# Order of the weight sums and place of the first bias load in a fused decoder layer on eight cores

## The chip, the cores and the metric

The kernel runs on all 8 cores of one Trainium2 chip. Each core works on 2048 of the 16384 tokens, with a halo of 128 tokens ahead of its own; no core waits for another. The metric is the device time of the slowest core in microseconds. Before the change it is 1209.76 us, the median of 3 runs (1209.59 to 1210.09).

## The reference

One decoder layer on x of (2, 8192, 1024) float32, in four parts:

```
x = x + 0.5 * swiglu(rms_norm(x, g1), Wg1, Wu1, Wd1)      # FFN 1, width 2816
h = rms_norm(x, g); z = h @ w_in                          # 1024 -> 2304: q k v | u B C
attn = sliding_window_sink_attention(q, k, v, sinks, rel_table)   # window 128, blocks of 128
conv = B * causal_conv3(C * u)
x = x + concat(rms_norm(attn), rms_norm(conv)) @ w_out
x = x + 0.5 * swiglu(rms_norm(x, g2), Wg2, Wu2, Wd2)      # FFN 2
out = rms_norm(x, gf)      # swiglu(h) = (silu(h @ Wg) * (h @ Wu)) @ Wd
```

The attention adds a bias table by relative distance and a mask to the scores before the softmax. The kernel takes both as inputs, `biasT` and `maskT`, 1 MB each.

## The kernel before

**Layout.** Activations are kept transposed: features on the partitions, tokens along the row. A core runs two stages of 1024 tokens (st 0 and st 1). A stage is FFN 1, the mixer (attention and convolution), and FFN 2; its tokens are two columns of 512 (t = 0, 1). The halo is carried only through FFN 1 of stage 0 (`has_halo`), with the small products of `halo_gu` (L710) and `down_halo` (L912).

**Products.** The FFN matmuls use a 2x2 block scheme with 7 products instead of 8 (Strassen in Winograd's form). For it each weight tile w (slots 0 to 3 of a [128, 7, 512] buffer, bf16) gets three sums, and one sum that replaces slot 2. They are computed on VectorE by `w_add` (L380):

```
sum 4 = w2 + w3      sum 5 = sum4 - w0      sum 6 = w1 - sum5      w3 ("s3"): slot 2 = w0 - w2
```

Sum 5 reads sum 4, and sum 6 reads sum 5; s3 reads neither. The table `PROD` gives the slot that each product reads: P1 slot 0, P2 slot 1, P5 slot 4, P6 slot 5, P3 slot 6, P7 slot 2 (after s3), P4 slot 3. A product of one weight tile with a 512-token column is 4 matmuls in the gate and up part, and 11 in the down part (over three tiles of 4, 4 and 3 chunks).

**Gate and up.** `ffn` runs over 11 pairs of weight tiles (ng for gate, nu for up). `pair` (a function of `ffn`) issues the products of one pair on TensorE: P1 of ng and nu, (halo), P5, P6 of ng, P5, P6 of nu, P2, P7, P4, P3. In a lead of kind `split` (FFN 2 of stage 0 and both FFNs of stage 1), P1 and P2 of pairs 1 and 2 come earlier (`part1`), pair 0 is computed plainly (L601), and pairs 1 and 2 then run P5 ng, P5 nu, P6 ng, P6 nu, and so on. FFN 1 of stage 0 has the lead `plain`: pairs 0 and 1 are computed plainly, and pair 2 is the first with sums.

**Down.** Three blocks dp = 0, 1, 2 of three tiles each go through `dprod` (L891) in the order P1, P2, P5, P6, P3, P7, P4; `xadd` (L721) adds each result from PSUM to x on VectorE. The columns left over are done by `plain_jg` (L835).

**Queues that set the order.** Each engine executes in program order. VectorE work that is not urgent goes into a Python list `bg` by `later(tag, fn)`; `drain(k)` puts the k oldest entries into VectorE's program, and `need(tag)` puts in everything up to the last entry with that tag. `ahead(j)` queues the sums of pair j while pair j-1 runs; `dsums(dp)` queues those of a down block. All sums of tile n have the tag `("w", n)`, and s3 has `("w3", n)`. `t_sums` (L817) queues sums of the hidden activations for the down part in the same list. What is queued one tile after another before is therefore: 4, 5, 6, s3 of one tile, then 4, 5, 6, s3 of the next.

**Transfers.** Weight tiles (512 KB, the third of a down block 384 KB) are loaded by DMAs issued on GpSimd's queue (L363) into 6 slots, as `release` frees them. In the pairs, the tiles of pair j+3 are asked for when slots 0 to 3 of pair j have been read. `load_bias` (L1404) loads bias and mask from SyncE's queue, behind a wait for the TensorE product just issued. It is called by `bias_now`, at the start of the down part of FFN 1, in both stages. `between1(j)` is called after pair j of FFN 1, and does nothing. `bias_parts` uses bias and mask near the end of the down part.

Of the kernel before, what the change touches and what calls it, by code (L numbers as in the profile page):

```python
# [191 lines left out]
def build_program():  # L192
# [17 lines left out]
    with ExitStack() as es:  # L210
# [169 lines left out]
            S.op("dve", lambda e: e.tensor_tensor(out=w[:, o, 0:c], in0=w[:, i0, 0:c], in1=w[:, i1, 0:c], op=op),  # L380
                 reads=[w.k(i0, slice(0, c)), w.k(i1, slice(0, c))], writes=[w.k(o, slice(0, c))])

        def w_sums(n, last=True):

            assert n < st_["issued"]
            later(("w", n), lambda: w_add(n, 4, 2, 3, ALU.add))
            later(("w", n), lambda: w_add(n, 5, 4, 0, ALU.subtract))
            later(("w", n), lambda: w_add(n, 6, 1, 5, ALU.subtract))
            if last:
                w_s3(n)  # L390

        def w_s3(n):
            later(("w3", n), lambda: w_add(n, 2, 0, 2, ALU.subtract))
# [4 lines left out]
        def later(tag, fn):  # L398
            bg.append((tag, fn))
# [12 lines left out]

        def w_early(n):
            early.add(n)
            w_sums(n)

        def drain_low(k):
            for _ in range(k):
# [3 lines left out]
        def need(tag):  # L422
            while any(t == tag for t, _ in bg):
                bg.pop(0)[1]()
# [148 lines left out]
        def ffn(st, tag, x, lead, lead_mid, between, has_halo, pre_jobs, after_mm, done0, done1, low_hook, last=False):  # L573
            def gprod(n, b, P, start):
                w = W[n % NSLOT]
                wi, which = PROD[P]
                need(("h", 0))
                if P > 2:
                    if P != 5:
                        need(("h", 1))  # L580
                    need(("t", {3: 0, 4: 4, 5: 1, 6: 2, 7: 3}[P]))
                if wi >= 4:
                    need(("w", n))
                if wi == 2:
                    need(("w3", n))

                def mm(e):
                    for c in range(4):
                        inst = e.matmul(ps[b], lhsT=w[:, wi, c * 128:(c + 1) * 128], rhs=h_op(which, c)[0],  # L589
                                        start=(start and c == 0), stop=(c == 3), skip_group_check=not start)  # L590
                    return inst
                S.op("pe", mm, reads=[w.k(wi)] + [h_op(which, c)[1] for c in range(4)], writes=[PB(b)])
# [149 lines left out]
            def ahead(j):  # L742

                if j < NPAIR:
                    for n in (base + 2 * j, base + 2 * j + 1):
                        if n not in early:
                            w_sums(n, not has_halo)
            base = st_["consumed"]
            kind, nlead = lead
            if kind == "plain":  # L750
# [116 lines left out]
            def dprod(dp, P, start, then=None):  # L867
                b = 3 * (dp % 2) + {1: 0, 2: 0, 6: 1, 7: 1, 4: 1, 5: 2, 3: 2}[P]
                wi, which = PROD[P]
                ns_ = dget(1 + dp)  # L870
                if P in (4, 5, 6, 7):
                    need(("T", P))
                for jg in range(3):
                    n = ns_[jg]
                    if jg == 2:
                        flush_pend(1 if (dp, P) == (2, 4) else 2)
                    if wi >= 4:
                        need(("w", n))
                    if wi == 2:
                        need(("w3", n))  # L880
                    w = W[n % NSLOT]

                    def rhs(j):
                        return T[:, TI[P], j, :] if P in TI else A[:, j, BQ[which[1]], :]

                    def rk(j):
                        return T.k(TI[P], j) if P in TI else A.k(j, BQ[which[1]])

                    def mm(e, jg=jg, w=w):
                        for c, j in enumerate(js(jg)):  # L890
                            inst = e.matmul(ps[b], lhsT=w[:, wi, c * 128:(c + 1) * 128], rhs=rhs(j),  # L891
                                            start=(start and jg == 0 and c == 0), stop=(jg == 2 and c == NJ[jg] - 1), skip_group_check=not start)
                        return inst
                    S.op("pe", mm, reads=[w.k(wi, slice(0, NJ[jg] * 128))] + [rk(j) for j in js(jg)], writes=[PB(b)])
                tick()
                if then is not None:
                    then()
                sq_step(3)
                drain(2)
                if dp > 0:  # L900
                    drain_low(1)
# [17 lines left out]
                    reads=[PB(b), xh.k(dp), xh.k(dp + 4)], writes=[xh.k(dp), xh.k(dp + 4)])  # L919

            def dsums(dp):
                for n in range(base + 25 + 3 * dp, base + 28 + 3 * dp):
                    w_sums(n, not has_halo)
            jobs.extend(pre_jobs)

            def first_prod(dp):
# [569 lines left out]
        for st in range(2):  # L1496
            x = X[st]
            first = st == 0

            def mix_h(t, x=x):  # L1500
                def f(r):
                    for kc in range(8):
                        later(("h", t), lambda kc=kc: h_mul(x, kc, t, G_MIX, r))
                return f

            def between1(j, st=st):
                return None
            if first:
                lead1 = ("plain", 2)
                mid1 = lead_mid_first  # L1510
            else:
                lead1 = ("split", 3)

                def mid1():
                    sq_step(3)
                    flush_pend()
                    low.extend(fin_bg)

            def bias_now(st=st):
                drain_low(99)  # L1520
                load_bias(st)
            ffn(st, "1", x, lead1, mid1, between1, first, [], lambda st=st: bias_parts(st), stat_done(0, mix_h(0)), stat_done(1, mix_h(1)), bias_now)
            def norm_t1(x=x):
                sq_step(3)
                flush_pend()
                assert not jobs
                drain(8)

            def ffn2_h(t, x=x):
                def f(r):  # L1530
                    for kc in range(8):
                        later(("h", t), lambda kc=kc: h_mul(x, kc, t, G_FFN2, r))
                        if t == 1 and kc == 3:
                            bg.append(h_sums()[0])
                return f
            mixer(st, x, norm_t1, stat_done(0, ffn2_h(0)), stat_done(1, ffn2_h(1)))
            flush()


            def lead_mid2(x=x):  # L1540
                sq_step(NSQ)
                flush_pend()
                assert not jobs
                bg.extend(h_sums()[1:3])
            if first:
                def between2(j):
                    if j == 1:
                        for t in range(2):
                            load(x1[:, t].rearrange("p a b -> p (a b)"), x_d[1, t], xsem[8 + t], x1.k(t), "sp",
                                 [(S.engs["pe"]["sem"], S.engs["pe"]["count"], "pe")])  # L1550

                def pre_done(t):
                    def f(r):
                        pre[t] = r
                    return f
                pj = [(x1, kc, t, 6 + t, kc == 0, kc == 7, stat_done(t, pre_done(t)) if kc == 7 else None, 1)
                      for t in range(2) for kc in range(8)]

                def after_mm2():
                    for t in range(2):  # L1560
                        for kc in range(8):
                            later(("h", t), lambda kc=kc, t=t: h_mul(x1, kc, t, G_FFN1, pre[t]))
                            if t == 1 and kc == 3:
                                bg.append(h_sums()[0])
                    bg.extend(h_sums()[1:3])
                    n = st_["consumed"] + 3
                    later_sums.append(n)
                later_sums = []
                fin_bg = []

                def fin_later(t, x=x):
                    def f(r):
                        for kc in range(8):
                            fin_bg.append(lambda kc=kc, r=r: fin_mul(0, x, kc, t, r))
                    return f
                ffn(st, "2", x, ("split", 3), lead_mid2, between2, False, pj, after_mm2, stat_done(0, fin_later(0)), stat_done(1, fin_later(1)), nop)
                w_early(later_sums[0] + 2)
            else:
                def fin_now(t, x=x):
                    def f(r):  # L1580
                        for kc in range(8):
                            later("fin", lambda kc=kc, r=r: fin_mul(1, x, kc, t, r))
                    return f
                ffn(st, "2", x, ("split", 3), lead_mid2, nop, False, [], nop, stat_done(0, fin_now(0)), None, nop, True)
# [115 lines left out]
```

How the kernel before makes its waits and increments, by code:

```python
            def body(e):  # L120
                for (waits, fn, tok) in self.engs[name]["ops"]:
                    for (sem, val) in waits:
                        e.wait_ge(sem, val)
                    inst = fn(e)
                    inst.then_inc(tok[0], 16 if tok[2] is None else 1)
                if name == "sp":
                    for (sem, val, _) in final_waits:
                        e.wait_ge(sem, val)
```

## Time and profile before

| | us |
|---|---|
| median of 3 runs | 1209.76 |
| profiled execution, its own time | 1211.5 |
| its span on the slowest core (core 3) | 1210.0 |
| spans of the eight cores | 1199.0 to 1210.0 |
| TensorE busy | 1141.7 (94% of the span) |
| VectorE busy | 720.9 (60%) |
| ScalarE busy | 469.2 (39%) |
| mean granted TensorE clock, core 3 | 0.994 |

TensorE executes nearly all the time; what it does not use is in waits. The largest are at the start of the kernel, where it waits for ScalarE's squares, and then in its waits for weight sums on VectorE.

### The profile page before, as it was taken

How to read it: one execution, taken by the hardware profiler on the slowest of the kernel's cores; microseconds unless marked ns; L12 is line 12 of the kernel's file. 1: busy time of each engine (PE TensorE's matmuls, PEld its weight loads, DVE VectorE, ACT ScalarE, POOL GpSimd, SP SyncE). 2: the span in 40 equal slices, each digit the busy share in tenths (PEclk: the TensorE clock that was granted, in tenths of full speed). 3: DMA queues.
4: the chain of work that ended last, by engine and by line, in shares of the span. 5: the costliest groups of instructions: out<-in, count | busy, mean ns of one | idle time of the engine just before them, and what ended most of it. 6: DMA issues, size and time to landing. Idle time of an engine off the chain costs nothing.

```text
span 1210.0 us, 18377 instructions; the slowest of 8 cores (1199.0 to 1210.0 us)
## 1 busy us (share of the span) xinstructions
PE 1141.7 (94%) x6082; PEld 533.2 (44%) x6082; DVE 720.9 (60%) x1333; ACT 469.2 (39%) x807; POOL 98.6 (8%) x182
## 2 busy tenths in 40 slices
PE   3899999999999999999998999999999899999996
PEld 0455555454444434444443444444444343444444
DVE  2466657544235676767573778764534566766845
ACT  4234442123434345453414454312334444454212
POOL 1001001011000000001010110101100001010110
PEclk9999999999999999999999999999999999999998
DMA  8554444649211239546255556664921134545553
GB/s 184 103 91 70 77 81 102 109 67 161 48 24 30 47 57 228 101 74 109 49 84 103 110 117 142 130 146 68 175 44 26 18 53 72 103 72 99 79 91 145
DMA packets 36859, 111.63 MB, mean 92 GB/s; under 512 B 3616, under 2 KB 13984, under 8 KB 36000
## 3 DMA queue, kind: packets, MB, share of 16 engines
q0 software_dynamic: 31584, 88.62, 43.7%
q1 hardware_dynamic: 4752, 20.78, 5.0%
q10 hardware_dynamic: 432, 1.07, 0.3%
q8 instruction: 51, 0.84, 0.3%
q14 instruction: 40, 0.33, 0.1%
HBM read 190.67 MB, written 8.39 MB: 165 GB/s over the span
## 4 chain that ended last, share of the span: by engine, by line
PE 80%; DMA 6%; DVE 6%; issue 4%; ACT 2%; DVEq 0%; POOL 0%; SPq 0%; ACTq 0%; POOLq 0%
PE psall L589 37%; PE psall L891 13%; PE psall L1089 10%; PE psall L601 4%; PE psall L1360 4%; DMA w_sb<-wf 4%; PE psall L835 3%; PE psall L554 2%; PE psall L710 2%; DMA w_sb<-wm 1%; DMA x_sb<-xs 1%; DVE w_sb L380 1%; PE psall L1244 1%; PE psall L1245 1%; ACT pT_sb L1249 1%
## 5 line engine op out<-in xcount | busy, mean ns | idle before, releaser
L589 PE MATMUL psall<-hq_sb,w_sb 128*128 128x512 bf16 x1248 | 284.0, 379 | 3.2 <-DVE w_sb L380 1.5
L589 PE MATMUL psall<-ht_sb,w_sb 128*128 128x512 bf16 x936 | 215.8, 379 | 7.1 <-DVE w_sb L380 7.1
L380 DVE TENSOR_TENSOR w_sb<-w_sb 128x512 bf16<-128x512 bf16 (+1 forms) x456 | 176.1, 414 | 25.6 <-DMA w_sb<-wf 6.6
L589 PEld LDWEIGHTS psall<-hq_sb,w_sb 128*128 128x128 bf16 x1248 | 120.4, 98 | 154.0 <-issue 12.9
L520 DVE TENSOR_TENSOR u_sb<-psall,u_sb 128x512 f32<-128x512 f32 x156 | 107.4, 691 | 113.4 <-PE psall L589 102.9
L363 POOL DMA_DIRECT2D w_sb<-wf x148 | 82.7, 560 | 962.2 <-DVE a_sb L531 296.8
L547 ACT ACTIVATE sq_sb<-x_sb 128x512 bf16<-128x512 f32 x110 | 66.8, 627 | 196.2 <-DVE x_sb L721 141.9
L589 PEld LDWEIGHTS psall<-ht_sb,w_sb 128*128 128x128 bf16 x936 | 89.8, 98 | 118.8 <-issue 15.2
L517 ACT ACTIVATE u_sb<-psall 128x512 f32<-128x512 f32 x156 | 93.1, 597 | 121.2 <-PE psall L589 104.0
L1089 PE MATMUL psall<-hq_sb,w_sb 128*128 128x512 bf16 x544 | 126.2, 386 | 6.1 <-DMA w_sb<-wm 3.1
L891 PE MATMUL psall<-a_sb,w_sb 128*128 128x512 bf16 x528 | 122.4, 379 | 2.2 <-DVE x_sb L721 1.7
L721 DVE SCALAR_TENSOR_TENSOR x_sb<-psall,x_sb 128x512 f32<-128x512 f32 x86 | 58.9, 689 | 77.4 <-PE psall L891 77.4
L488 DVE SCALAR_TENSOR_TENSOR hq_sb<-x_sb,gains_sb,rs_sb 128x512 bf16<-128x512 f32 x96 | 65.6, 746 | 48.4 <-ACT rs_sb L463 47.0
L891 PE MATMUL psall<-T_sb,w_sb 128*128 128x512 bf16 x396 | 93.5, 379 | 0.0
L531 DVE TENSOR_TENSOR a_sb<-psall,sl_sb 128x512 bf16<-128x512 f32 x98 | 66.8, 685 | 36.6 <-PE psall L601 16.9
L1089 PEld LDWEIGHTS psall<-hq_sb,w_sb 128*128 128x128 bf16 x544 | 52.7, 99 | 71.7 <-issue 13.2
L523 ACT ACTIVATE u_sb<-u_sb 128x512 f32<-128x512 f32 x78 | 49.1, 630 | 79.1 <-DVE u_sb L520 75.9
L891 PEld LDWEIGHTS psall<-a_sb,w_sb 128*128 128x128 bf16 x528 | 51.3, 98 | 64.3 <-issue 3.6
L523 ACT ACTIVATE sl_sb<-psall 128x512 f32<-128x512 f32 x98 | 57.7, 595 | 51.6 <-PE psall L601 29.7
L601 PE MATMUL psall<-hq_sb,w_sb 128*128 128x512 bf16 x320 | 71.9, 381 | 2.7 <-DMA w_sb<-wf 2.7
L517 ACT ACTIVATE psall<-psall 128x512 f32<-128x512 f32 x78 | 45.4, 582 | 70.5 <-PE psall L891 52.4
L835 PE MATMUL psall<-a_sb,w_sb 128*128 128x512 bf16 x308 | 68.6, 379 | 0.0
(109 smaller groups left out, 940.2 us busy)
## 6 DMA issues: line engine op xcount, KB each, us to landing
w_sb<-wf POOLq DMA_DIRECT2D x128, 512.0 KB, 6.9
w_sb<-wm POOLq DMA_DIRECT2D x16, 768.0 KB, 15.1
outT<-x_sb SPq DMA_DIRECT2D x16, 512.0 KB, 3.9
w_sb<-wf POOLq DMA_DIRECT2D x20, 384.0 KB, 7.9
x_sb<-xs SPq DMA_DIRECT2D x2, 2048.0 KB, 19.7
x_sb<-xs SPq DMA_DIRECT2D x6, 512.0 KB, 14.8
eb_sb<-biasT SPq DMA_DIRECT2D x2, 1024.0 KB, 6.4
mk_sb<-maskT SPq DMA_DIRECT2D x2, 1024.0 KB, 11.3
```

The costliest lines, as they stand in the source:

```text
L363: S.op("pool", lambda e, o=o, src=src: e.dma_start(out=o, in_=src), writes=[kk], dma=wsem[n % NSLOT], extra=gates.get(n, ()))
L380: S.op("dve", lambda e: e.tensor_tensor(out=w[:, o, 0:c], in0=w[:, i0, 0:c], in1=w[:, i1, 0:c], op=op), reads=[w.k(i0, slice(0, c)), w.k(i ...
L517: S.op("act", lambda e: e.activation(out=o, in_=src, func=AF.Copy, scale=scale), reads=[sk], writes=[ok])
L520: S.op("dve", lambda e: e.tensor_tensor(out=o[:], in0=ps[b], in1=u[:], op=ALU.add), reads=[PB(b), u.k()], writes=[o.k()])
L523: S.op("act", lambda e: e.activation(out=o[:], in_=src, func=AF.Silu), reads=[sk], writes=[o.k()])
L531: S.op("dve", lambda e: e.tensor_tensor(out=A[:, j, q, :], in0=src, in1=s[:], op=ALU.mult), reads=[sk, s.k()], writes=[A.k(j, q)])
L547: S.op("act", lambda e, job=job, q=q: e.activation(out=q[:], in_=x_ap(job[0], job[1], job[2]), func=AF.Square), reads=[x_k(job[0], job[1], ...
L589: inst = e.matmul(ps[b], lhsT=w[:, wi, c * 128:(c + 1) * 128], rhs=h_op(which, c)[0], start=(start and c == 0), stop=(c == 3), skip_group_ ...
L601: inst = e.matmul(ps[b], lhsT=w[:, wi, c * 128:(c + 1) * 128], rhs=hq[:, 2 * half + t, c, :], start=(half == 0 and c == 0), stop=(half == ...
L835: inst = e.matmul(ps[b], lhsT=w[:, 2 * (o // 4) + fh, c * 128:(c + 1) * 128], rhs=A[:, j, 2 * fh + t, :], start=(j == 0 and fh == 0), stop ...
L891: inst = e.matmul(ps[b], lhsT=w[:, wi, c * 128:(c + 1) * 128], rhs=rhs(j), start=(start and jg == 0 and c == 0), stop=(jg == 2 and c == NJ ...
L1089: inst = e.matmul(ps[bank][:, 0:n], lhsT=wf(kc), rhs=h_ap(kc, t, c0, c0 + n), start=(kc == 0), stop=(kc == 7))
```

## The change

Two edits. First, `w_sums` takes a list of tiles and queues the sums across them: 4 of each, 5 of each, s3 of each (if it belongs there), 6 of each. Each sum has its own tag, and a product asks for its own slot. `ahead` passes the two tiles of a pair, `dsums` the three of a down block; `w_early` passes one. Second, in stage 0 `load_bias(0)` is called after pair 5 of FFN 1 instead of at the start of its down part. In stage 1 it stays.

```
-        def w_sums(n, last=True):
-            assert n < st_["issued"]
-            later(("w", n), lambda: w_add(n, 4, 2, 3, ALU.add))
-            later(("w", n), lambda: w_add(n, 5, 4, 0, ALU.subtract))
-            later(("w", n), lambda: w_add(n, 6, 1, 5, ALU.subtract))
+        def w_sums(ns_, last=True):
+            for n in ns_:
+                assert n < st_["issued"]
+                later(("w", 4, n), lambda n=n: w_add(n, 4, 2, 3, ALU.add))
+            for n in ns_:
+                later(("w", 5, n), lambda n=n: w_add(n, 5, 4, 0, ALU.subtract))
             if last:
-                w_s3(n)
+                for n in ns_:
+                    w_s3(n)
+            for n in ns_:
+                later(("w", 6, n), lambda n=n: w_add(n, 6, 1, 5, ALU.subtract))
...
                 if wi >= 4:
-                    need(("w", n))
+                    need(("w", wi, n))                    # in gprod and in dprod
...
-                    for n in (base + 2 * j, base + 2 * j + 1):
-                        if n not in early:
-                            w_sums(n, not has_halo)
+                    w_sums([n for n in (base + 2 * j, base + 2 * j + 1) if n not in early], not has_halo)
...
-                for n in range(base + 25 + 3 * dp, base + 28 + 3 * dp):
-                    w_sums(n, not has_halo)
+                w_sums(range(base + 25 + 3 * dp, base + 28 + 3 * dp), not has_halo)
...
             def between1(j, st=st):
-                return None
+                if st == 0 and j == 5:
+                    load_bias(0)
...
             def bias_now(st=st):
                 drain_low(99)
-                load_bias(st)
+                if st == 1:
+                    load_bias(st)
```

In FFN 1 of stage 0 s3 is queued apart, behind the halo product (`has_halo`), in both versions.

## Rows read from the trace of the kernel before

**Rows 1.** The page's busy line, and TensorE's waits: us in total, times, longest.
```profile
PE 1141.7 (94%) x6082; PEld 533.2 (44%) x6082; DVE 720.9 (60%) x1333; ACT 469.2 (39%) x807; POOL 98.6 (8%) x182
...
PE psall L589 <- DVE w_sb L380: 8.7, 8, 1.6
...
PE psall L891 <- DVE x_sb L721: 1.7, 2, 1.5
...
PE psall L891 <- DMA w_sb<-wf: 0.5, 1, 0.5
```

**Rows 2.** Timeline, stage 0, FFN 1, pair 2: start, us, engine, line, count, [idle before].
```profile
68.11 5.80 DVE L380 TENSOR_TENSOR w_sb<-w_sb 128x512 bf16<-128x512 bf16 x13
...
68.67 2.75 PE L589 MATMUL psall<-ht_sb,w_sb 128*128 128x512 bf16 x12 [0.75 <-DVE w_sb L380]
...
73.83 2.75 PE L589 MATMUL psall<-hq_sb,w_sb 128*128 128x512 bf16 x12 [1.54 <-DVE w_sb L380]
```

**Rows 3.** Timeline of VectorE: two sums of one tile, twice.
```profile
419.81 0.75 DVE L380 TENSOR_TENSOR w_sb<-w_sb 128x512 bf16<-128x512 bf16 x2
...
444.93 0.95 DVE L380 TENSOR_TENSOR w_sb<-w_sb 128x512 bf16<-128x512 bf16 x2
```

**Rows 4.** Timeline, stage 0, FFN 2, pair 2 of the split lead.
```profile
450.67 1.03 PE L589 MATMUL psall<-ht_sb,w_sb 128*128 128x512 bf16 x4
...
452.44 3.54 DVE L380 TENSOR_TENSOR w_sb<-w_sb 128x512 bf16<-128x512 bf16 x8
...
453.34 2.75 PE L589 MATMUL psall<-ht_sb,w_sb 128*128 128x512 bf16 x12 [1.64 <-DVE w_sb L380]
```

**Rows 5.** Timeline, the pair after it, pair 3.
```profile
463.15 3.62 PE L589 MATMUL psall<-ht_sb,w_sb 128*128 128x512 bf16 x16
...
463.34 3.54 DVE L380 TENSOR_TENSOR w_sb<-w_sb 128x512 bf16<-128x512 bf16 x8
```

**Rows 6.** Timeline, pair 2 of the split lead in stage 1, FFN 1.
```profile
670.15 2.75 PE L589 MATMUL psall<-ht_sb,w_sb 128*128 128x512 bf16 x12 [1.64 <-DVE w_sb L380]
```

**Rows 7.** Timeline, start of the down part in stage 1: FFN 1, last row FFN 2.
```profile
784.22 3.81 DVE L380 TENSOR_TENSOR w_sb<-w_sb 128x512 bf16<-128x512 bf16 x9
...
791.13 3.18 PE L891 MATMUL psall<-T_sb,w_sb 128*128 128x512 bf16 x14
...
795.01 0.68 DVE L721 SCALAR_TENSOR_TENSOR x_sb<-psall,x_sb 128x512 f32<-128x512 f32 x1
...
795.84 1.89 PE L891 MATMUL psall<-a_sb,w_sb 128*128 128x512 bf16 x8 [1.53 <-DVE x_sb L721]
...
1144.87 1.89 PE L891 MATMUL psall<-a_sb,w_sb 128*128 128x512 bf16 x8 [0.21 <-DVE x_sb L721]
```

**Rows 8.** Stage 0, FFN 1, down: tile issues at 203.5, their landings, TensorE; landings at 225.6 and 226.5.
```profile
203.51 1.81 POOL L363 DMA_DIRECT2D w_sb<-wf  x3 [12.92 <-PE psall L912]
...
DMA to landing us min/median/max: 14.3/16.4/17.8
...
217.13 4.91 PE L891 MATMUL psall<-a_sb,w_sb 128*128 128x512 bf16 x22
...
222.52 0.81 PE L891 MATMUL psall<-a_sb,w_sb 128*128 128x512 bf16 x3 [0.48 <-DMA w_sb<-wf]
...
DMA to landing us min/median/max: 10.0/10.5/11.1
```

**Rows 9.** Pair 8's second tile issued; pair 7's first sums; landings at 459.5 and 460.4.
```profile
120.47 0.53 POOL L363 DMA_DIRECT2D w_sb<-wf  x1 [0.34 <-DVE a_sb L531]
...
137.04 0.95 DVE L380 TENSOR_TENSOR w_sb<-w_sb 128x512 bf16<-128x512 bf16 x2
...
DMA to landing us min/median/max: 16.2/16.9/17.6
```

**Rows 10.** Stage 1, FFN 1: landing of the tile issued at 787.53; VectorE at 799.68.
```profile
DMA to landing us min/median/max: 9.8/9.8/9.8
...
799.68 0.75 DVE L380 TENSOR_TENSOR w_sb<-w_sb 128x512 bf16<-128x512 bf16 x2
```

More of the change, by code:

```diff
@@ L414, in w_early @@
             early.add(n)
-            w_sums(n)
+            w_sums([n])
         def drain_low(k):
@@ L877, in dprod @@
                     if wi >= 4:
-                        need(("w", n))
+                        need(("w", wi, n))
                     if wi == 2:
```

## The prediction, made before the changed kernel was run

> **What bounds the kernel now.** I read the page's busy line first, then TensorE's waits, then the timeline around each wait. TensorE is busy for 1141.7 of 1210.0 us, so the kernel is worth what TensorE waits, and nothing else of VectorE's 720.9 us counts. TensorE waits for weight sums 8 times, 8.7 us in all, for additions to x 1.7 us, and for a weight tile of the down part 0.5 us [rows 1]. The 8 waits lie in four places, two in each: the first pair with sums of every FFN pass. From the second such pair on the sums are a pair ahead and no wait for them is left. So the change can bring a few us at most, all of it at the starts.
>
> Two numbers are needed. A matmul follows the one before it after 0.216 us: 16 take 3.62 and 4 take 1.03 [rows 4, 5], 2.59 / 12. A product of one tile is 4 of these, 0.865 us. The profile's idle counts from the end of a record, which reaches some 0.16 us past the moment when the next matmul could start (1.03 against 0.865), so I work with starts.
>
> VectorE's sums: sums 4 and 5 of one tile take 0.95, sums 6 and s3 take 0.75 [rows 3]. The first two depend on each other, the others don't. Let a sum last L, with d to the next start if that one reads its result and i if not: L + d = 0.95, L + i = 0.75. The 8 sums of [rows 4] (s3, 4, 5, 6, s3, 4, 5, 6) have 4 dependent steps and 3 others: L + 4d + 3i = 3.54. That gives L = 0.42, d = 0.53, i = 0.33. The 13 sums of [rows 2], 7 dependent steps and 5 others, then come to 5.79; the row has 5.80. In the new order no sum reads the one right before it where there are two or three tiles, so every step is i.
>
> **Part 1a, pair 2 of the first FFN.** Before: VectorE reaches 5 ng at 68.11 and does 13 sums without a gap. P6 of ng starts when the first is done, 68.67. P7 of ng needs s3 of ng, which stands behind all six sums of pair 3 (it is queued after the halo product), the 12th of the 13, and starts at 73.83 [rows 2]. Start of the 12th: 68.11 + 7 x 0.53 + 4 x 0.33 = 73.14, its end 73.56, and 0.27 more to the matmul. After: 4 nu comes first, then 5 ng, which ends at 68.11 + 0.33 + 0.42 = 68.86; P6 starts some 0.14 later (68.11 + 0.42 to 68.67), at 69.0, so 0.3 later than before. s3 of ng is still 12th, but all steps are i: it ends at 68.11 + 11 x 0.33 + 0.42 = 72.16, plus 0.27 = 72.4. TensorE gets there from P6 by 69.0 + 4 x 0.865 = 72.5. P7 at 72.5 instead of 73.83: **-1.3**. In the later pairs of this FFN everything is ahead; only the order is changed, 0.
>
> **Part 1b, pair 2 of the split leads** (FFN 2 of stage 0, both FFNs of stage 1). Before: P5 ng starts at 450.67, P5 nu could follow at 451.53, but 4 nu is second behind s3 ng when VectorE comes to it at 452.44, and it starts at 453.34; P6 ng follows at 454.20 [rows 4]. After: of this pair's sums 4 ng and 4 nu are done in pair 1. I count the list: pair 1 begins with the 4 sums of its own nu, one hidden sum and 8 sums for pair 2, and 2 + 2 + 2 + 1 entries are drained; what remains is 5, 5, s3, s3, 6, 6. So P5 nu starts at 451.53 and ends at 452.40. P6 ng needs 5 ng, now the first in VectorE's run: 452.44 + 0.42 + 0.14 = 453.0, against 454.20. **-1.2**, and 0.6 of wait remains. 5 nu, s3 and the rest arrive in time (0.33 apart, products 0.865). The first wait of each lead, for 4 nu in pair 1, stays: that sum is first in the queue in both versions.
>
> What is late next: the new order drains 7 entries in pair 1 where a `need` pulled out 8 before, and again two fewer in pair 2, so pair 3 starts with 7 of its own 8 sums undone (before: 4). VectorE comes to them at 463.34, with 4 nu and then 5 ng: 463.34 + 0.33 + 0.42 + 0.14 = 464.23; P6 ng would start at 463.15 + 0.865 = 464.02 [rows 5]. **+0.2**. In pair 4 5 ng is first, 463.90 on that scale, in time; each pair drains 9 and queues 8. Per lead -1.0, and there are three with the same 1.64 wait [rows 4, 6]: **-3.0**.
>
> **Part 1c, start of the down part.** In stage 1 VectorE is behind by itself here: hidden sums, 12 weight sums and xadds without a gap, and the P3 product at 795.84 waits for the xadd of P5 at 795.01 [rows 7]. TensorE could start it at 791.13 + 14 x 0.216 = 794.15. The first 9 of the 12 sums take 3.81 with 4 dependent steps; with none, 4 x 0.2 = 0.8 less, and 0.1 for the last three, so the xadd and P3 come 0.9 earlier: **-0.9**. In FFN 2 the same wait is 0.21 + 0.16 long and goes whole: **-0.4**. In stage 0 TensorE waits for nothing here: 0.
>
> At this point the Trainium skill speaks against the change: "VectorE: DVE Perf Modes", section "The DRAIN you can't avoid", says that the next VectorE operation starts only when the pipeline is empty, and that semaphores between chained operations cost nothing extra. By it the order of the same sums would be worth nothing in itself. The trace disagrees (0.95 against 0.75); what would follow is rival A.
>
> **Part 2, bias and mask of stage 0.** They go out at 203 beside three tiles, which land 14.3 to 17.8 us after their issue; the second and third of the next three, issued at 225.6 and 226.5 with no other load beside them, need 10.0 and 11.1 [rows 8]. The last of the first three, issued by 204.6, lands at 204.6 + 17.8 = 222.4, and a product that could start at 217.13 + 22 x 0.216 = 221.88 starts at 222.52: **-0.6** when the load is gone. It also takes away VectorE's own wait for the first of the three, and is what makes the new order safe there: the third tile's sum 4 is now third instead of seventh of these nine, near 219. In the new place the load leaves SyncE after pair 5, near 121.5; nothing else stands in that queue until x of stage 1. Beside it are the tiles of pair 8, the second issued at 120.47 and wanted, in the new order, by the second sum of pair 7, 137.04 + 0.33 [rows 9]: 16.9 us. Two tiles beside the 4 MB of x landed after 16.2 and 17.6 us [rows 9]; here the load is half that and the tiles go first. Bounds of this cost: none, and 0.7 of a stall on VectorE, which the halo pair hides (its s3 has 0.8 of new slack from i for d). I take 0.
>
> **Sum**, against the execution's own times: -1.3 - 3.0 - 0.9 - 0.4 - 0.6 = -6.2. Span 1210.0 to 1203.8, its own time 1211.5 to 1205.3. The median is 1.7 below that execution's time, so it becomes 1209.76 - 6.2 = **1203.5 us**. The gains add, because TensorE carries the path between them and what waits for DMA later is issued when TensorE frees a slot, so it moves along.
>
> **The rivals.**
> A. The spacing doesn't depend on who reads whom: 3.54 / 8 = 0.44 [rows 4] for any order. Then 1a gives 0 (s3 is 12th in both), 1c gives 0, 1b keeps -3.0 and part 2 -0.6: -3.6, **1206.2**. For it: both orders were never seen with these tiles side by side. Against: two equations and the 5.80 as a check.
> B. The queue comes out longer than I count, and P5, P6 or P7 of the pairs after it meet sums not yet done; each of three leads gives back its 1.0, or VectorE's lateness moves into pairs 3 to 5. Left are 1.3 + 1.3 + 0.6 less some 1.0 to 2: -1 to -2, **1208.3**, within no change. For it: 0.2 is already found in pair 3. Against: each pair drains one more than it queues.
> C. Slower: in the down part VectorE now asks for the third tile with its third sum, not its ninth, and xadds are queued behind it. In stage 1 that tile lands 9.8 us after 787.53, 797.3, beside the load that stays; the third sum would be at 799.68 - 0.9 [rows 10], 1.5 later. If such tiles need 17.8 [rows 8], VectorE stands for 6.5 us, TensorE meets it in P4 after about 2 us of slack, and loses some 4.5. There are 8 such blocks (two in each of four passes); with three stalled the gain is gone: +7, **1211 to 1217**. It decides from a landing of some 13 us on. Against: of the down part's landings that I read, those that part 2 relieves are the only ones above 11.1.
> D. The change doesn't reach the slowest core's path, e.g. another tile or activation ends every wait it shortens: 0 to -2, in the same band as B.
>
> **How the numbers follow.** Forecast 0.60; A 0.16; B and D 0.16; C 0.08. Anything over 0.2% is 2.4 us, about what a measurement of this kernel can tell from no change. Forecast and A lie below 1207.3, with some of A's and a little of the forecast's weight near the border: faster 0.78, same 0.15, slower 0.07. The range: below, if all of 1b's remaining 0.6 and the 0.2 go in each lead (-2.4) less what is unsure elsewhere, 1201.8; above, past A to the near part of B, 1207.2.
>
> **What would show it.** P7 of pair 2 in the first FFN waits under 0.4 instead of 1.54. In the three leads the 1.64 wait before P5 nu is gone, with one of 0.4 to 0.6 before P6 ng, and about 0.1 in pair 3. Eight waits for w_sb become about 1.4 + 1.2 + 1.6 us or so, some 4 in all instead of 8.7. Nine weight sums at the start of the down part take 3.0 instead of 3.81, and 12 or 13 sums of two tiles in the first FFN take 4.4 instead of 5.80; if these lengths stay, A is right. The wait of TensorE for w_sb from DMA at 222 is gone and tiles issued there land within 11 us. If VectorE waits for w_sb from DMA in the down part, C is at work. A time over 1207.3 makes the prediction wrong.

## The result, and the profile after

The changed kernel takes 1207.20 us, the median of 14 runs, beside 1209.75 for the kernel before on the same chip: ratio 0.9976, 95% interval 0.9969 to 0.9983, that is 2.9 us faster (2.1 to 3.8); the two medians differ by 2.6. Some executions fall into a slower state of the chip, one of the 14 on each side here, and the ratios and the medians given under the experiments leave these out. The forecast was 6.2 us faster. The sign is right, the size is less than half, and 1203.5 is missed by 3.7. The time lies at the upper edge of the stated range (1201.8 to 1207.2), where the prediction had put rival A and the near part of B and not its own sum.

The profiled execution alone would have misled: 1205.68 against 1211.5, 5.8 faster. The kernel before was profiled in an execution 1.75 above its median, the changed one in an execution 1.5 below its own. Part of that shows on the pages: TensorE's waits for the tiles of the mixer and of the plainly computed products come to 5.8 us in the one and 2.9 in the other, and the change touches neither.

The page's busy line and TensorE's waits (us in total, times, longest):

```profile
PE 1142.0 (95%) x6082; PEld 534.4 (44%) x6082; DVE 702.6 (58%) x1333; ACT 469.3 (39%) x807; POOL 98.6 (8%) x182
```
```profile
PE psall L593 <- DVE w_sb L380: 5.2, 9, 1.2
PE psall L1090 <- ACT pT_sb L1250: 4.9, 5, 2.2
...
PE psall L893 <- DVE x_sb L725: 0.6, 1, 0.6
```

TensorE does the same work. Its waits for weight sums went from 8.7 to 5.2 us, for additions to x from 1.7 to 0.6 [rows 1]. The forecast had some 4 us in 8 waits; there are 9 in 5.2. The `pT_sb` line is new in the argument: it was 4.2 us with a longest wait of 1.9 before, in the mixer, where the change does nothing.

Pair 2 of the first FFN, beside [rows 2]:

```profile
67.98 4.44 DVE L380 TENSOR_TENSOR w_sb<-w_sb 128x512 bf16<-128x512 bf16 x13
...
68.99 2.75 PE L593 MATMUL psall<-ht_sb,w_sb 128*128 128x512 bf16 x12 [1.19 <-DVE w_sb L380]
71.58 3.62 PE L593 MATMUL psall<-hq_sb,w_sb 128*128 128x512 bf16 x16
```

The same 13 sums take 4.44 instead of 5.80, P6 starts at 68.99, and P7 follows without a wait: as forecast to 0.1.

Pair 2 of the split lead in stage 1, FFN 1, then the start of that FFN's pairs 3 and 4, and VectorE beside pair 4:

```profile
665.76 1.89 PE L593 MATMUL psall<-ht_sb,w_sb 128*128 128x512 bf16 x8 [0.55 <-DVE w_sb L380]
...
674.72 3.80 PE L593 MATMUL psall<-ht_sb,w_sb 128*128 128x512 bf16 x16
...
686.98 1.03 PE L593 MATMUL psall<-ht_sb,w_sb 128*128 128x512 bf16 x4
688.93 2.75 PE L593 MATMUL psall<-ht_sb,w_sb 128*128 128x512 bf16 x12 [0.92 <-DVE w_sb L380]
```
```profile
686.93 1.41 DVE L1473 SCALAR_TENSOR_TENSOR x_sb<-x_sb,gains_sb,rs_sb 128x512 f32<-128x512 f32 x2
688.26 2.77 DVE L380 TENSOR_TENSOR w_sb<-w_sb 128x512 bf16<-128x512 bf16 x8
```

The same place in pair 4 of the kernel before:

```profile
692.01 1.41 DVE L1472 SCALAR_TENSOR_TENSOR x_sb<-x_sb,gains_sb,rs_sb 128x512 f32<-128x512 f32 x2
692.06 3.62 PE L589 MATMUL psall<-ht_sb,w_sb 128*128 128x512 bf16 x16
```

The wait of 1.64 [rows 6] became 0.55 before P6, as forecast, and pair 3's 16 matmuls take 3.80 instead of 3.62, the forecast 0.2. But in pair 4 there is a wait of 0.92 that the kernel before didn't have. VectorE first does two multiplications of the final norm, those of the stage before (L1473, 1.41 us), then the sums, and 5 ng, which P6 needs, is now the first of these. In the kernel before the multiplications stand in the same place and TensorE's 16 matmuls run through.

Start of the down part in stage 1, FFN 1, beside [rows 7]:

```profile
780.22 2.90 DVE L380 TENSOR_TENSOR w_sb<-w_sb 128x512 bf16<-128x512 bf16 x9
...
790.05 0.68 DVE L725 SCALAR_TENSOR_TENSOR x_sb<-psall,x_sb 128x512 f32<-128x512 f32 x1
```
```profile
790.88 1.89 PE L893 MATMUL psall<-a_sb,w_sb 128*128 128x512 bf16 x8 [0.56 <-DVE x_sb L725]
```

From the first sum to the xadd that P3 waits for it was 10.79 us; it is 9.83, 0.96 less. In FFN 2 the wait is gone (the matmuls at 1138.91 start without one).

The down part of stage 0, FFN 1, where bias and mask were loaded, beside [rows 8]: TensorE, then the issues with KB each and us to landing.

```profile
215.75 5.56 PE L893 MATMUL psall<-a_sb,w_sb 128*128 128x512 bf16 x25
```
```profile
w_sb<-wf POOLq DMA_DIRECT2D x2, 512.0 KB, 7.7
w_sb<-wf POOLq DMA_DIRECT2D x1, 384.0 KB, 10.6
```

The tiles land after at most 10.6 instead of 17.8 us, and 25 matmuls run where the stall of 0.48 cut them after 22.

Next, the span by stage. The timeline of each core gives the time between the same two matmuls. Each entry is the shortest of the eight cores, so a clock drop or a late load that leaves one core out isn't in it. Not in the table are the start up to the first halo product (49 us), the stretch from the last halo product of the down part to the mixer's first V product (27 to 31), the W_out products (35.5 in each stage) and the end (12). Their shortest times differ between the two kernels by 0.6 and 0.5 in the first two, which vary by over 1 us from core to core, and by at most 0.1 in the others.

```
stage                                  before   after   change  forecast
FFN 1 stage 0, pairs                   127.52  126.27   -1.25   -1.3
FFN 1 stage 0, down                     67.02   67.02    0      -0.6 (before's slowest core: 67.7)
mixer stage 0, V to W_out              102.66  103.10   +0.44    0
FFN 2 stage 0, pairs                   138.97  138.18   -0.79   -1.0
its down part + FFN 1 stage 1, pairs   214.08  214.18   +0.10   -1.0
FFN 1 stage 1, down                     76.86   75.90   -0.96   -0.9
mixer stage 1                           99.28   99.51   +0.23    0
FFN 2 stage 1, pairs                   138.64  137.66   -0.98   -1.0
FFN 2 stage 1, down                     73.04   72.68   -0.36   -0.4
sum of changes                                          -3.57   -6.2
```

So -3.6 us is seen in the undisturbed stages, inside the interval of the timed -2.9. Five entries differ from the forecast by 0.2 or more: the lead of stage 1 (1.1), the bias load (0.6), the two mixers (0.4 and 0.2), which the change does not touch, and the lead of FFN 2 in stage 0 (0.2). The mean of the eight cores' spans says the same as the table: 1200.5 over the changed kernel's executions, against 1203.9, 1204.1 and 1204.2 in the three later sets of executions of the kernel before.

### The profile page after: what moved, and what is told of

Read it like the earlier page. It is cut to its first block, busy times and chain, and to the rows that moved or that the text cites. A ratio compares the mean times of both kernels' runs of the same rounds, so it can differ in the third digit from the quotient of the medians.

```text
span 1204.0 us, 18370 instructions; the slowest of 8 cores (1195.2 to 1204.0 us)
## 1 busy us (share of the span) xinstructions
PE 1142.0 (95%) x6082; PEld 534.4 (44%) x6082; DVE 702.6 (58%) x1333; ACT 469.3 (39%) x807; POOL 98.6 (8%) x182
## 4 chain that ended last, share of the span: by engine, by line
PE 84%; DVE 5%; DMA 4%; issue 3%; ACT 2%; DVEq 0%; SPq 0%; POOL 0%; ACTq 0%; POOLq 0%
PE psall L593 37%; PE psall L893 15%; PE psall L1090 10%; PE psall L605 5%; PE psall L1361 4%; PE psall L837 4%; DMA w_sb<-wf 2%; PE psall L558 2%; PE psall L714 2%; DMA x_sb<-xs 1%; PE psall L1245 1%; PE psall L914 1%; PE psall L1246 1%; DMA w_sb<-wm 1%; ACT pT_sb L1250 1%
## 5 line engine op out<-in xcount | busy, mean ns | idle before, releaser
L380 DVE TENSOR_TENSOR w_sb<-w_sb 128x512 bf16<-128x512 bf16 (+1 forms) x456 | 160.8, 411 | 7.2 <-DMA w_sb<-wf 6.4
```

## The experiments

A core's program lists the waits of an instruction in an order that comes from a Python set, and that order differs between builds. `b_fix` and `a_fix` are the kernels before and after with the order set (VectorE, ScalarE, TensorE); all others but `a_rev` are made from these two. Each kernel is compared with the kernel before run on the same chip, on three chips in all: 1210.27 us for the first four, 1210.52 for `a_low`, `b_pad1`, `a_lead` and `a_best`, 1210.29 for `a_rev` and those with 15 or 7 memsets. Kernels of different chips are compared by their ratios.

**The parts of the change.** Theories: T, the terms as forecast, with the mixers' loss from the order of waits (W) or from something else; rival, that the bias load is most of what is missing.

```
 b_fix = before, a_fix = after, both with
+        for k, (sem, val) in sorted(mx.items(), key=lambda kv: (rank.get(kv[0], -1), ...)):
 order_fix = a_fix with load_bias(0) back at the start of the down part
 bias_fix  = b_fix with
+                if st == 0 and j == 5:
+                    load_bias(0)
```

> The kernel before, with one thing fixed: where an instruction waits for several semaphores, the waits stand in one set order (VectorE, ScalarE, then TensorE). In the kernel as it is that order comes from a Python set and differs from build to build. Theory W (the order of the waits costs something): the changed kernel's mixer of stage 0 took 0.4 us more than the one before on every core, because a multiplication that waited for TensorE first and ScalarE second now has them the other way round; then this kernel shows that 0.4 us too (v projection to first W_out matmul 103.1 us on a core without a clock dip, 104.8 with one) and the second mixer 99.5 instead of 99.3; 0.5 to 1.5 us slower than before. Rival: the 0.4 us come from the changed kernel's other order on VectorE; then this one measures as before, 102.7 and 99.3.

> The changed kernel with the same set order of waits. By the stages of the two traces the change itself brings 1.2 us in the first FFN's pair 2, 0.8 in the lead of stage 0's second FFN, 0 in stage 1's first, 1.0 in its second, 1.0 and 0.35 in the down parts of stage 1: 4.35 us against the kernel before with the same order of waits (ratio 0.9964). If the clock dip in the first mixer is what eats the rest and has to do with the change, the difference to that kernel stays near 2.7 us.

> The order of the sums alone, with the same set order of waits; bias and mask are loaded where they were. Theory: all of the gain is here, 4.2 us against the kernel before with that order of waits, but the third tile of the first down block (lands 17.8 us after its issue beside the load) is now wanted by the third sum: VectorE stands for up to 4 us near 219, and TensorE loses 0 to 2 us there. Rival: nothing is lost there, and the time is that of the whole change within 0.3 us.

> The early load of bias and mask alone, the sums in the old order, the same set order of waits. Forecast of the prediction: 0.6 us faster than the kernel before with that order. By the stages of all cores: that wait for a tile was there on one core and half on another of eight, the down part takes 67.0 us on the other six; so 0.0 to 0.2 us, same within noise.

Measured: b_fix 1210.06 us, ratio 0.9997 (0.9987 to 1.0007); a_fix 1206.86, 0.9970 (0.9959 to 0.9980); order_fix 1207.13, 0.9972 (0.9960 to 0.9984); bias_fix 1209.55, 0.9999 (0.9989 to 1.0009). So the order of the sums is all of the gain that the time can tell. a_fix is 3.3 us under b_fix, which the noise doesn't tell from either number of its expectation (4.35, and 2.7 if the mixer eats the rest). The bias load alone can't be told from nothing. The down part of stage 0 shows why: over the eight cores it takes 67.14 us on the mean in the kernel before, 67.36 in b_fix, 67.46 in order_fix, and 67.02 where the load is early. It is longer than 67.02 on two, three and four of the eight cores, by 0.2 to 2.0 us, and not at all on the others. In the profiled executions the slowest core was one of these in the kernel before (67.7) and in order_fix (68.5), not in b_fix. Part 2 is worth 0.1 to 0.4 on the mean core. As order_fix was expected to show, VectorE stands for late tiles near 219 there (5.0 us in three waits on core 2), and TensorE loses 0.4 to 1.5 on four cores.

Setting the order of waits evens out the second mixer (99.3 and 99.5 both become 99.0), not the first: 102.5 in b_fix against 102.9 in a_fix. To press W further, the changed kernel was built with the waits on TensorE ahead of those on ScalarE:

> The changed kernel with the other set order of waits (TensorE ahead of ScalarE in each instruction). Theory (the order of the waits inside an instruction has no part in the first mixer's 0.4 us): 102.9 there; the second mixer may move by up to 0.5, as 99.3, 99.5 and 99.0 have been seen for mixed and for set orders. Rival: it decides; then 102.5 or over 103.2.

Measured 1207.05 us, 0.9973 (0.9963 to 0.9984), first mixer 102.8, second 99.0. W falls for the first mixer, and for the second it doesn't matter which of the two set orders stands.

**The lead of stage 1.** `a_low` starts the final multiplications at pair 5 instead of 3, three per pair in pairs 6 to 9.

```
-                if j > 2:
-                    drain_low(2)
+                if j > 4:
+                    drain_low(3 if 6 <= j <= 9 else 2)
```

> The changed kernel with the set order of waits, and the 16 final multiplications of stage 0's output, which stage 1's first FFN does beside its pairs (2 after pair 3, and so on), start two pairs later: pair 3 and 4 issue none, pairs 6 to 9 three each. Theory (they are what costs the gain of that lead): in the changed kernel 2 of them, 1.4 us, stand ahead of sum 5 in pair 4, where the new order has two sums fewer behind it, and TensorE waits 0.9 us; then the stretch from stage 0's last down product to stage 1's last gate and up product is 0.9 to 1.1 us shorter than in the changed kernel (213.0 instead of 214.0 at the least over the cores), all else the same. Rival: the wait comes from a weight tile or from the lead itself; then it stays.

Measured 1204.50 us, the median of three, 0.9957 (0.9941 to 0.9972). Pair 4 in it, TensorE and VectorE:

```profile
688.36 3.62 PE L594 MATMUL psall<-ht_sb,w_sb 128*128 128x512 bf16 x15
```
```profile
688.38 2.77 DVE L381 TENSOR_TENSOR w_sb<-w_sb 128x512 bf16<-128x512 bf16 x8
```

No multiplication stands ahead of the sums and no wait is left (of the 16 matmuls the trace has 15); the stage takes 212.9 instead of a_fix's 214.1, and only this stage moved. Beside b_fix, where it takes 213.8, the lead then gives 0.9 of the 1.0 us that the forecast had counted for it. The timed gain over a_fix (1.6 by the ratios) is near that size, though the intervals overlap.

**The first mixer.** In the kernel before (core 0), then the changed one (core 1), the fourth multiplication of the convolution in stage 0; idle before in brackets:

```profile
334.33 0.69 DVE L1193 TENSOR_TENSOR conv_sb<-psall,bS_sb 128x512 f32<-128x512 f32 x1 [1.28 <-ACT bS_sb L1184]
```
```profile
338.97 0.69 DVE L1194 TENSOR_TENSOR conv_sb<-psall,bS_sb 128x512 f32<-128x512 f32 x1 [1.63 <-PE psall L1260]
```

One instruction starts 0.35 later, and 0.36 arrives at TensorE, whose next wait for `pT_sb` is 2.25 us instead of 1.89. Its operands are no later (PE and ScalarE before it stand as they did). What differs is its place: the new order of sums needs 29 wait instructions fewer on VectorE in all, but one more up to here, so in VectorE's program this is instruction 701, where it was 700. `b_pad1` is b_fix with one memset of 32 numbers at the very start, and nothing of the change:

```
+        for i_ in range(1):
+            S.op("dve", lambda e: e.memset(halo[:, 32:33], 0.0), writes=[halo.k()])
```

> The kernel before with the set order of waits, and one tiny VectorE memset more at its very start. Theory (place in the instruction stream): with the sums in the new order the fourth multiplication of the convolution's output in stage 0 is VectorE's instruction 701 instead of 700, and starts 0.35 us later after the same releases, and so the first mixer takes 102.9 us instead of 102.5 on cores without a clock dip. Then this kernel takes 102.9 too, and has that multiplication late. Rival (the sums' order itself does it): 102.5, not late.

Measured 1210.66 us, 1.0001 (0.9992 to 1.0010). Its trace, core 0:

```profile
334.13 0.69 DVE L1194 TENSOR_TENSOR conv_sb<-psall,bS_sb 128x512 f32<-128x512 f32 x1 [1.63 <-PE psall L1260]
```

The mixer takes 102.9, as in a_fix. So the loss belongs to the place, not to the order of the sums. The same memset took the second mixer from 99.0 to 98.7, so a place can gain as well. `a_pad15` moves the changed kernel on with 15 memsets:

> The changed kernel with the set order of waits, and 15 tiny VectorE memsets at its start, so that the fourth multiplication of the convolution's output is VectorE's instruction 716 instead of 701. Theory (a place that recurs every 16 instructions or a multiple costs 0.35 us, and 700 is not such a place): 716 behaves as 700; the first mixer takes 102.5 us on cores without a clock dip, and the dip comes on about half of the cores instead of four in five; 0.8 us less on the mean core. Rival (the distance from the start doesn't matter, only that something changed, or the period is another): 102.9 stays or another instruction is late.

The expectation counts 15 places; in the trace it is 29, for each memset after the first brought a wait of its own. Measured 1205.02 us, 0.9962 (0.9950 to 0.9975), which the time can't tell from a_fix; mixer 102.5. Its trace, core 0:

```profile
338.72 0.69 DVE L1195 TENSOR_TENSOR conv_sb<-psall,bS_sb 128x512 f32<-128x512 f32 x1 [1.28 <-ACT bS_sb L1186]
```

The 0.35 is gone, with no other edit.

**The waits that the change left.** The first wait of each lead and the 0.55 come from sums reached too late. `a_lead` moves them up:

```
                 part1_out(1)
+                drain(2)
+                ahead(1)
+                drain(4)
                 gplain(ng, 1, 0, 1)
...
                 fin_pair(0)
-                ahead(1)
```

> The changed kernel with the set order of waits; in the split leads the hidden sums and the four sums of pair 1's up tile are issued right behind part1_out(1), where VectorE is idle for 3.5 us, instead of after pair 0. Theory (what is left of the waits in the leads, 0.4 + 0.6 + 0.2, and 0.9 in pair 4 of stage 1's first FFN, comes from sums that VectorE reaches too late): each of the three leads gains 1.2 to 1.5 us and the 0.9 goes as well, 4.3 to 5.3 us against the changed kernel with set waits, ratio to it 0.996. Rival (VectorE is then late with the products of pair 0, and TensorE waits for those): 1 to 2 us.

Measured 1201.03 us, 0.9921 (0.9908 to 0.9933): 5.9 below a_fix by the ratios. Of TensorE's waits for sums one is left, of 1.1 us, in the first FFN; in the three leads the matmuls run on.

The three leads' stages take 136.4, 211.5 and 136.1 instead of 137.9, 214.1 and 137.6: 5.6 us, a little more than the 4.3 to 5.3 expected. `a_best` adds the same for the first FFN: `ahead(nlead)` stands ahead of the plain products of pair 1's second column, and the making of diagonals, with a copy of the identity, goes to the low queue.

```
+                ahead(nlead)
                 plain_t(1, *get(1), 1)
                 bg.extend(h_sums()[3:4])
-                ahead(nlead)
...
-                later("setup", lambda i=i: mkdiag(i))
+                low.append(lambda i=i: mkdiag(i))
```

> The same, and in the first FFN the sums of pair 2 are queued before the second half of pair 1, and the identity and convolution diagonals move to the queue of work that is not urgent. Theory: the wait of 1.2 us before P6 of pair 2 goes too, 1.3 us more than the kernel with the changed leads alone, some 6 us against the changed kernel; near 1201.

Measured 1201.00 us, 0.9911 (0.9897 to 0.9925). The pairs of the first FFN take 124.9 instead of 126.2 on undisturbed cores, and the mean core over all executions is 1.3 below a_lead's (1193.6 against 1194.9), but the time of the slowest core can't tell the two apart. With 15 and 7 memsets ahead of it, for the mixer:

> The kernel with the earlier sums in all leads, shifted by 15 places in the same way: 102.4 to 102.6 in the first mixer, 0.8 us less on the mean core than without the shift; near 1200.

> The same shifted by 7 places (that multiplication is instruction 708). If the period is 16 or more and only the places right behind 700 are bad, 102.5 too; if it is 8, as the one at 700, 102.5; if the period is 4 or an odd one, 102.9.

Measured 1199.44 us, 0.9912 (0.9897 to 0.9927), and 1199.16, 0.9909 (0.9894 to 0.9924); mixer 102.5 in both. The 0.8 that the mean core was to gain did not come with 15 memsets: measured against the kernel before it is 10.6 lower, and 10.5 in a_best. Best is best_pad7, 11.0 us under the kernel before, though among the last three kernels the intervals tell nothing apart.

## Why the prediction was right in kind and wrong in size

- **What bounds the kernel** held: TensorE was busy for 1141.7 us before and 1142.0 after, and each gain stands at a wait of TensorE.
- **The spacing rule** (0.33 between sums that don't read each other, 0.53 where one does) held: 13 sums 4.44 (forecast 4.4), 9 sums 2.90 (3.0). Rival A, which priced part 1a and 1c at nothing, is refuted: order alone was worth 1.36 us on 13 sums. The prediction set the Trainium skill beside it and read it too shortly. "VectorE: DVE Perf Modes", section "The DRAIN you can't avoid", does say that the next operation doesn't start until the pipeline is empty, but it adds that "A next op that is not held starts earlier". This case's trace agrees with the addition: a sum lasts 0.42 us, and one that doesn't read it starts 0.33 after its start. So the section doesn't speak against the change.
- **1a** -1.3, measured -1.25. **1c** -0.9 and -0.4, measured -0.96 and -0.36.
- **1b failed in one of its three leads.** The step was "What is late next": "In pair 4 5 ng is first, 463.90 on that scale, in time". That scale is FFN 2 of stage 0. I read that lead alone and multiplied by three because the 1.64 waits are equal. In stage 1, FFN 1, the low queue gives VectorE 1.41 us of final multiplications ahead of the sums from pair 3 on. The prediction's account of pair 4 had them at nothing. They were there before too, but at the start of pair 4 VectorE had then done 29 sums of that FFN, and 26 in the new order, where 24 belong to the pairs before. So all sums of ng were ready before and 5 ng is not now. It cost 1.1 to 1.2; a_low shows it by taking it away. This is rival B, in one lead of three. The other two gave -0.8 and -1.0.
- **Part 2** -0.6, measured 0.1 to 0.4 on the mean core: the mechanism held (landings, wait gone), its size was one core's. The term was read from the core that ended last in one execution; on six of the eight cores of that execution the wait is 0. No cost of the new place shows (bias_fix 0.9999).
- **The mixer** was not in the sum: +0.4 in the first, of which 0.35 to 0.4 is the one late instruction (b_pad1, a_pad15), and +0.2 in the second, which is gone once the order of waits is set.
- **Rival C** did not happen: VectorE waits for a weight tile in the down part of stage 1's FFN 1 on three of eight cores, by 0.17 to 1.24 us, and TensorE's one wait there is 0.56 or 0.57 on all eight.

From -6.2: 1.1 for stage 1's lead, 0.2 for that of FFN 2 in stage 0, 0.6, 0.4 and 0.2, and 0.1 in small differences, leave -3.6. What took the 0.2 of that other lead is open. The 0.7 between -3.6 and the timed -2.9 is not settled; it lies within the interval, and the mean core, some 3.5 lower, is nearer to the table than the slowest. The clock drops told of below are one candidate: in the two profiled executions they raised the first mixer by 1.0 on the mean core, where the table has 0.4.

## What to carry to other kernels

Put instructions that don't read each other next to each other, and count the gain from two rows of the engine's own timeline. A lead with the same wait as another is not the same lead: follow the queue of each to its end, with all that is queued beside the sums, for the work ahead is also the cover of what comes later. And take a term from all cores, not from the core that was last in the profile, and compare medians rather than two profiled executions.

## What the runs showed of the chip that was not expected

**The place of an instruction.** The multiplication started 0.35 us late at place 701 of VectorE's program (after, b_pad1, and the others with the new order) and not at 700 (before, b_fix, bias_fix), 730 (a_pad15, best_pad15) or 714 (best_pad7, where the expectation says 708). What makes a place a bad one is open: no run tests it.

**The clock in the mixer.** After TensorE's wait for `pT_sb` the granted clock sometimes falls. The changed kernel, core 3 and core 1; columns are us, busy time of PE, PEld, DVE, ACT, POOL (instructions), granted clock, DMA share, GB/s:

```profile
344.00:346.00 2.00, 2.00 (x7) 0.75 (x6) 0.16 (x1) 0.13 (x2) 0.00 (x0) 0.66 0.03 8
346.00:348.00 2.00, 2.00 (x6) 0.76 (x5) 0.00 (x0) 0.50 (x1) 0.00 (x0) 0.50 0.00 0
```
```profile
345.00:347.00 2.00, 2.00 (x11) 0.94 (x10) 0.16 (x1) 0.60 (x1) 0.00 (x0) 1.00 0.03 8
```

Core 3 runs at half clock, 1.2 GHz, for some 3 us and takes 104.8 for the mixer; core 1, after the same wait, stays at 2.4 GHz and takes 103.1. So a drop costs 1.7 us. In the 2 us ahead of these rows TensorE was busy for 0.80 us on core 3 and 0.88 on core 1. At place 700 it came on 13 of 24 cores (three kernels), at 701 on 50 of 64 (eight kernels), each from one execution. But the padded kernels, where nothing is late, show it on 6 (a_pad15), 7 (best_pad15) and 6 (best_pad7) of 8, where a_pad15 was expected to have it on about half. So it isn't shown that the longer wait brings the drop. A drop of the same kind comes at some 50 us in the first FFN (core 3: 0.50 from 52 to 54) and costs 1.6: on 5 of 8 cores before, on 3 after, and on all 8 in a_pad15.
